# Order of the first loads, place of the latent transposes, first expert copy, and four filler matmuls in a two-layer hybrid decoder step

**Profiler page.** One profiled execution on the slowest core, in us unless ns is written; L12 is line 12 of the kernel. 1 busy time (PEld: TensorE's weight loads), 2 busy tenths in 40 slices (PEclk: granted clock), 3 DMA queues, 4 the chain that ended last, 5 costly groups with the idle time before them and its releaser, 6 DMA issues.

```text
span 1269.0 us, 20124 instructions
## 1 busy us (share of the span) xinstructions
PE 1139.0 (90%) x8158; PEld 877.6 (69%) x8158; DVE 543.8 (43%) x1130; ACT 294.2 (23%) x600; POOL 115.4 (9%) x123
## 2 busy tenths in 40 slices
PE   3999999998999899999399999999999989999950
PEld 3877667666776788888287767775678658888830
DVE  0338266667246211111563815675745541111128
ACT  1322353234211111111131324323431111111110
POOL 0000010132002300000300000112300130000020
PEclk9999999999999999999699997999999979999975
DMA  9394052266605699998840003324652169999953
GB/s 325 120 364 132 21 158 65 84 214 209 259 1 185 223 360 359 369 371 309 280 148 12 1 21 108 112 84 155 209 214 106 42 245 344 351 370 367 352 189 118
DMA packets 72150, 252.33 MB, mean 199 GB/s; under 512 B 9376, under 2 KB 27660, under 8 KB 60556
## 3 DMA queue, kind: packets, MB, share of 16 engines
q1 hardware_dynamic: 54398, 188.12, 41.1%
q0 software_dynamic: 16288, 61.09, 14.3%
q10 hardware_dynamic: 1390, 2.06, 0.5%
HBM read 202.56 MB, written 52.49 MB: 201 GB/s over the span
## 4 chain that ended last, share of the span: by engine, by line
PE 77%; DVE 10%; DMA 6%; issue 3%; ACT 3%; POOL 1%; SPq 0%; DVEq 0%; ACTq 0%
PE PS L1943 18%; PE PS L1545 10%; PE PS L1950 9%; PE PS L1831 6%; PE PS L1495 4%; PE PS L1715 4%; PE PS L1636 3%; PE PS L1653 3%; DVE arena L1160 2%; DMA ring<-in_cache,idx_i 2%; PE PS L1750 2%; PE PS L1935 2%; PE PS L1595 2%; PE PS L1644 2%; PE PS L1692 2%
## 5 line engine op out<-in xcount | busy, mean ns | idle before, releaser
L1943 PEld LDWEIGHTS PS<-arena,ring 128*128 128x128 f32 x2048 | 236.8, 194 | 20.8 <-issue 20.8
L1943 PE MATMUL PS<-arena,ring 128*128 128x128 f32 x2048 | 237.6, 277 | 6.6 <-DVE arena L1411 6.6
L1545 PE MATMUL PS<-xt_mem,ring 128*128 128x288 f32 x640 | 160.2, 413 | 0.0
L1545 PEld LDWEIGHTS PS<-xt_mem,ring 128*128 128x128 f32 x640 | 122.9, 193 | 36.5 <-issue 2.6
L1950 PE MATMUL PS<-ring,arena 128*128 128x512 f32 x256 | 114.8, 592 | 0.0
L1415 DVE TENSOR_TENSOR arena<-arena,PS 128x256 f32<-128x256 f32 x32 | 13.5, 421 | 226.5 <-ACT arena L891 226.5
L610 POOL DMA_INDIRECT ring<-in_cache,idx_i x48 | 45.5, 948 | 475.0 <-PE PS L1545 280.2
L1160 DVE STREAM_TRANSPOSE arena<-ring 128x1280 f32<-128x1280 f32 x48 | 70.3, 1492 | 29.2 <-DMA ring<-in_cache,idx_i 26.5
L1950 PEld LDWEIGHTS PS<-ring,arena 128*128 128x128 f32 x256 | 46.4, 191 | 46.9 <-issue 46.9
L891 ACT ACTIVATE arena<-PS 128x256 f32<-128x256 f32 x32 | 12.3, 384 | 267.1 <-PE PS L1943 267.1
L1715 PE MATMUL PS<-arena 32*64 32x512 f32 x1024 | 59.1, 593 | 2.5 <-DVE arena L1160 2.0
(11 more groups left out here) (331 smaller groups left out, 1599.5 us busy)
## 6 DMA issues: line engine op xcount, KB each, us to landing
ring<-in_w_gate SPq DMA_DIRECT2D x32, 1024.0 KB, 6.8
ring<-in_w_up SPq DMA_DIRECT2D x32, 1024.0 KB, 8.9
ring<-in_w_down SPq DMA_DIRECT2D x32, 1024.0 KB, 8.8
ys<-arena SPq DMA_DIRECT2D x32, 512.0 KB, 9.0
arena<-xs SPq DMA_DIRECT2D x30, 512.0 KB, 9.5
ring<-in_w_in SPq DMA_DIRECT2D x14, 1024.0 KB, 17.5
xs<-zero SPq DMA_DIRECT2D x1, 12288.0 KB, 40.2
ys<-zero SPq DMA_DIRECT2D x1, 4096.0 KB, 51.5
```

The costliest lines, as they stand in the source:

```text
L1545: ins = pe.matmul(PS[:, bank, 0:n], w[:, c, P * j:P * j + P], xT[:, c, lo:lo + n], start=(c == 0), stop=(c == KC - 1))
L1943: ins = pe.matmul(PS[:, 2 + q, C * n:C * n + C], w[:, c, P * (n % 2):P * (n % 2) + P], XET[:, q, c, :], start=(c == 0), stop=(c == KC - 1))
```

**Old kernel.**

| | before |
|---|---|
| time, median of 3 runs | 1273.14 us (1272.76 to 1275.36) |
| the profiled execution, its own time | 1270.95 us |
| its span | 1269.0 us |
| PE busy | 1139.0 us (90%) |
| PE's share of the chain that ended last | 77% |
| DVE, ACT busy | 543.8, 294.2 us |
| mean granted PE clock | 0.953 |
| PE's granted clock, 400 to 410, 410 to 420, 420 to 430 us | 1.00, 0.83, 0.83 |
| PE's granted clock, 1030 to 1040 us | 0.51 |
| DMA in the first 20 us | 0.91 busy, 273 GB/s |
| DMA at 24 to 33 us, slices of 1.5 us | 407 to 432 GB/s |
| landing after issue: constants, x_prompt, x_sample | 4.6, 15.2, 17.8 us |

**Computes.**

```python
for l in range(2):
    proj = x @ w_in[l]                      # 1024 -> 1696 columns
    xa, ga, gb, gc, ub, cq, ckv, kr = split(proj)
    ya = rglru(causal_dwconv(xa)) * gelu(ga)        # scan over time
    yb = gb * causal_dwconv(gc * ub)
    q  = rms_norm(cq) @ w_uq;  ckv = rms_norm(ckv);  kr = rope(kr)
    yc = latent_attention(q, ckv, kr)       # prompt: causal; decode: 4096 cached keys, paged
    x  = layer_norm(ALPHA * x + concat(ya, yb, yc) @ w_out[l])
    # top-1 group of 4, top-2 experts in it; 16 experts of width 256
    x  = layer_norm(ALPHA * x + moe(x))
```

**Patch.** Five things. The x tile 0 goes ahead of the constants and is alone in what PE first waits for; then come two slabs of w_in (the second only its 160 used columns), the rest of x with a semaphore of its own, the parameters, four more slabs and the query weights, all in one queue (before, parameters and query weights were in ACT's queue). The latents are transposed after `project(7)` instead of `project(5)`, with `project(8)` ahead of the w_uk matmuls; ACT's and DVE's copies move accordingly, DVE's behind its scans and second convolution. `xet_copy(0, 0)` on DVE goes ahead of the overflow table. Four matmuls of constants, 128x128 by 128x512, with an output nobody reads, are put in front of four waits of PE. GpSimd waits for the state stores itself, and SyncE no longer does before it goes on.

```diff
+            def w_in_load(l, n):
+                m = KC * 160 if n == 1 else SLAB
+                sp.dma_start(slab(n % RING)[:, 0:m], lay(a["w_in"], l)[:, n, 0:m]).then_inc(ring_loaded[n % RING], 16)
+
+            x_prompt = a["x_prompt"].rearrange("a (t p) d -> p (a t) d", p=P)
+            sp.dma_start(X[:, 0:1, :], x_prompt[:, 0:1, :]).then_inc(x_loaded, 16)
             sp.dma_start(const[:, :], a["const"][:, 0:C_ROW]).then_inc(const_loaded, 16)
-            sp.dma_start(X[:, 0:4, :], a["x_prompt"].rearrange("a (t p) d -> p (a t) d", p=P)).then_inc(x_loaded, 16)
-            sp.dma_start(X[0:64, 4, :], a["x_sample"].rearrange("b s d -> (b s) d")).then_inc(x_loaded, 16)
-            for n in range(RING):
+            for n in range(2):
                 w_in_load(0, n)
+            sp.dma_start(X[:, 1:4, :], x_prompt[:, 1:4, :]).then_inc(x_rest, 16)
+            sp.dma_start(X[0:64, 4, :], a["x_sample"].rearrange("b s d -> (b s) d")).then_inc(x_rest, 16)
+            load_params(sp, 0)
+            for n in range(2, RING):
+                w_in_load(0, n)
+            load_queries(sp, 0)
...
-                sp.wait_ge(out_stored, count(l, out_stored, 16 * 10))
-                sp.sem_inc(states_stored, 1)
...
                 pool.wait_ge(ot_taken, count(l, ot_taken, 4))
-                pool.wait_ge(states_stored, count(l, states_stored, 1))
+                pool.wait_ge(out_stored, count(l, out_stored, 16 * 10))
...
-                if l == 0:
-                    load_params(act, l)
-                    load_queries(act, l)
...
+                for m in range(6, 8):
+                    fm_copy(m)
                 for t in range(TILES):
                     act.wait_ge(kt_made, count(l, kt_made, t + 1))
...
-                for m in range(6, 8):
-                    fm_copy(m)
+                fm_copy(8)
                 for h in range(NH):
...
-                for m in range(8, 10):
-                    fm_copy(m)
+                fm_copy(9)
...
                 gated(1)
 
-                for t in range(TILES):
-                    r = rows(t)
-                    dve.wait_ge(kt_made, count(l, kt_made, t + 1))
-                    dve.tensor_copy(CKT[:, cols(t)], PS[:, 6 + t % 2, 0:r])
-                    dve.tensor_copy(KRT[:, cols(t)], PS[0:ROPE, 6 + t % 2, P:P + r]).then_inc(ckt_ready, 1)
-
                 for j in range(2):
...
                 dve.sem_inc(st_ready, 1)
+
+                for t in range(TILES):
+                    r = rows(t)
+                    dve.wait_ge(kt_made, count(l, kt_made, t + 1))
+                    dve.tensor_copy(CKT[:, cols(t)], PS[:, 6 + t % 2, 0:r])
+                    dve.tensor_copy(KRT[:, cols(t)], PS[0:ROPE, 6 + t % 2, P:P + r]).then_inc(ckt_ready, 1)
...
+                xet_copy(0, 0)
+
                 own.settle()
                 own.link(dve.tensor_tensor(OVT, INC[0:1, 1:NE + 1].unsqueeze(1).to_broadcast([1, OVER, NE]),
...
-                xet_copy(0, 0)
                 h_mul(0, 0)
...
             pe.wait_ge(const_loaded, 16)
-            pe.wait_ge(x_loaded, 32)
+            pe.wait_ge(x_loaded, 16)
...
+                    elif t == 1:
+                        pe.wait_ge(x_rest, 32)
...
                 for m in range(4, 6):
                     project(m)
 
+                for m in range(6, 8):
+                    project(m)
+
                 pe.wait_ge(norm_ready, count(l, norm_ready, TILES + 1))
...
-                for m in range(6, 8):
-                    project(m)
+                project(8)
...
-                for m in range(8, 10):
-                    project(m)
+                project(9)
...
+                def keep_clock():
+
+                    pe.matmul(PS[:, 6, :], ones, const[:, 0:512], start=True, stop=True)
+
...
                 dispatch(2)
 
+                keep_clock()
                 pe.wait_ge(m_ready, count(l, m_ready, 2))
...
+                keep_clock()
                 pe.wait_ge(oh_ready, count(l, oh_ready, 2))
                 pe.wait_ge(x_ready, count(l, x_ready, TILES))
                 dispatch(3)
...
+                keep_clock()
                 pe.wait_ge(xd_taken, count(l, xd_taken, 2))
                 turn_e(XE[:, 0, :], xet_made)
+                keep_clock()
                 g_step(0, 0, 0)
```

More of the change, by code:

```diff
@@ L129, in build @@
         lasting = {}
-        for name in ["x_loaded", "table_loaded", "const_loaded", "xs_zeroed", "zero_ready", "dve_own", "act_own", "held"]:
+        for name in ["x_loaded", "x_rest", "table_loaded", "const_loaded", "xs_zeroed", "zero_ready", "dve_own", "act_own", "held"]:
             lasting[name] = ctx.enter_context(nc.semaphore(name))
         x_loaded, table_loaded, const_loaded = (lasting[n] for n in ["x_loaded", "table_loaded", "const_loaded"])
+        x_rest = lasting["x_rest"]
         xs_zeroed, zero_ready = (lasting[n] for n in ["xs_zeroed", "zero_ready"])
@@ L195, in build @@
         ov_done = sem("ov_done", 1)
-        v_used, out_stored, states_stored = sem("v_used", 5), sem("out_stored", 16 * 10), sem("states_stored", 1)
+        v_used, out_stored = sem("v_used", 5), sem("out_stored", 16 * 10)
         ov_loaded, ov_pe, ov_act, ov_dve, ov_stored = (
@@ L419, in _ @@
         def _(sp):
-            sp.dma_start(const[:, :], a["const"][:, 0:C_ROW]).then_inc(const_loaded, 16)
-            sp.dma_start(X[:, 0:4, :], a["x_prompt"].rearrange("a (t p) d -> p (a t) d", p=P)).then_inc(x_loaded, 16)
-            sp.dma_start(X[0:64, 4, :], a["x_sample"].rearrange("b s d -> (b s) d")).then_inc(x_loaded, 16)
-            def w_in_load(l, n):
-                sp.dma_start(slab(n % RING), lay(a["w_in"], l)[:, n, :]).then_inc(ring_loaded[n % RING], 16)
-            for n in range(RING):
-                w_in_load(0, n)
+            def w_in_load(l, n):
[3 more added lines that the diff above has]
+            sp.dma_start(X[:, 0:1, :], x_prompt[:, 0:1, :]).then_inc(x_loaded, 16)
+            sp.dma_start(const[:, :], a["const"][:, 0:C_ROW]).then_inc(const_loaded, 16)
+            for n in range(2):
+                w_in_load(0, n)
+            sp.dma_start(X[:, 1:4, :], x_prompt[:, 1:4, :]).then_inc(x_rest, 16)
[4 more added lines that the diff above has]
+            load_queries(sp, 0)
             for l in range(DEPTH):
@@ L592, in _ @@
                 sp.dma_start(dst, X[0:rows(t), t, :]).then_inc(x_loaded, 16)
-            sp.wait_ge(x_loaded, 32 + 16 * TILES)
+            sp.wait_ge(x_loaded, 16 + 16 * TILES)
+            sp.wait_ge(out_stored, count(DEPTH - 1, out_stored, 16 * 10))
         @block.gpsimd
@@ L1390, in _, with xet_copy @@
                 own(pick(slot_b[:, :, :], posf, 0, EARLY))
+                def xet_copy(e, q):
+                    dve.wait_ge(xet_made, count(l, xet_made, 2 * e + 2))
+                    dve.tensor_copy(XET[:, q, 4:8, :], v3(PS[:, 1, :], 4)).then_inc(xet_dve, 1)
+                xet_copy(0, 0)
                 own.settle()
@@ L1406, in _ @@
                 own.link(dve.tensor_tensor(w12[:, 1, :], w12[:, 0, :], DG[:, :, 4], ALU.mult))
-                def xet_copy(e, q):
-                    dve.wait_ge(xet_made, count(l, xet_made, 2 * e + 2))
-                    dve.tensor_copy(XET[:, q, 4:8, :], v3(PS[:, 1, :], 4)).then_inc(xet_dve, 1)
                 def h_mul(e, q):
```

**Estimate beforehand.** PE, busy for 90% of the span, was taken to bound the kernel. Start 12.5, latents 2.7, first expert 3 and constants 3.5 us sum to 21.7 us less: 1251.5 us, range 1244 to 1260.

**After the run.** Change in run time: -1.4%.

| | before | after |
|---|---|---|
| time, median (range) of 4 runs each | 1272.95 us (1269.34 to 1275.36) | 1252.77 us (1252.59 to 1256.75) |
| ratio of the times, 95% interval | | 0.9858 (0.9825 to 0.9892) |
| span of the profiled execution | 1269.0 us | 1250.7 us |
| mean granted PE clock | 0.953 | 0.964 |
| PE busy | 1139.0 us | 1143.0 us |

The kernel is 20.2 us faster by the medians, and 18.3 us by the profiled spans. PE is 4.0 us busier, and the eight fillers (four in each layer, about 1.0 us each) are in that; DVE and ACT are busy as long as before. What went is waiting, and time at the lower clock.

The account below looks back on a forecast made before the run.

Parts of the forecast that it names:

- PE sets the end: Whole kernel: PE stays the last engine nearly everywhere behind the changed places, so freed waits reach the end almost whole.
- Start: Kernel start: the second tile's transposes start at 14 to 15 us instead of 27.69 us, 12.5 us less.
- Latents: Latents' transposes: each layer's 2.3 us wait for DVE goes, about 1 us for ACT comes, 2.7 us less for both layers.
- First expert's copy: Before the first expert: PE's 2.83 us wait for DVE's copy falls to about 0.9 us, 3 us less for both layers.
- clock of the fillers: Dispatch and first expert: constant matmuls fill waits at nearly no cost and hold the clock, 3.5 us less for both layers.

**Why the total came out close and its terms did not.**

The main cause of the measured 20.2 us is the start of the kernel, and the place of the latents' transposes is second. With the new load order alone the kernel took 0.9921 (0.9892 to 0.9951) of the time before, and the first of the ten projections started at 44.4 us, where it was 54.3 us in the profile before and 53.2 us in two other kernels with the old order. With the latents turned later alone, the stretch from that projection to the queries took 90.8 us instead of 94.1 us in each layer. In the profiles before and after these are 9.8 us and 6.5 us (3.3 and 3.2 us in the two layers), 16.3 of the 18.3 us by which the spans differ. The remaining 2 us are changes at the first experts (0.3 us slower in layer 0, 1.8 us faster in layer 1) and small differences elsewhere.

PE sets the end: right. It was said that what PE's waits give back reaches the end almost whole. With the new order alone no stretch behind the first loads took longer than in kernels with the old order, so the gain at the start was not taken back.

Start, 12.5 us expected, 9.8 us measured: the step was right and 2.7 us too large. It was reckoned that PE begins near 6 us, that its first tile is done near 14.5 us, and that the rest of x, 4.6 MB with all that is loaded ahead of it, has landed at 14 to 15 us. PE began at 6.5 us. It then waited 2.07 us for w_in, where it had waited 0.69 us for ACT before, and was done with the first tile at 16.0 us. The last part of x landed later still (DMA of the kernel after over the first 60 us, GB/s in slices of 1.5 us, and one of its loads with its time to landing):

```profile
GB/s 0 213 388 296 134 404 417 421 415 423 242 291 211 386 421 421 431 421 410 401 406 283 19 0 0 0 0 0 0 0 104 289 289 328 387 388 380 388 386 388
...
X<-in_x_sample SPq DMA_DIRECT2D x1, 256.0 KB, 14.7
```

The loads up to the last part of x, the decode rows, are 4.77 MB (the 4.6 MB were in units of 1024 KB). The first ten slices add up to 4.67 MB by 15.0 us, so 4.77 MB had moved at about 15.4 us. The load of the decode rows was issued at 3.1 us and landed 14.7 us later, at 17.8 us, 2.4 us behind that; some of what had moved by then belonged to other loads. For the constants, early in the queue, the same lag was 0.9 us. The Trainium skill, "DMA: Bandwidth & Descriptors", section "Queues, rings and completion order", says that completion is not first in, first out for one issuing engine. This trace fits that but does not show it: bytes of later loads moved ahead of this landing, and no later load is seen to complete first.

Latents, 2.7 us expected for both layers: the sign was right, the size was not, 6.5 us. It was said that the wait for DVE goes and that about 1 us a layer for ACT comes. The wait for DVE, 4.6 us in both layers, went, and the waits for ACT grew only from 0.6 to 1.3 us: 3.9 us won. The other 2.6 us, by difference, are the clock behind the wait, which the prediction put at nothing. Before, the 2.3 us of waiting for DVE were followed by projections at a granted clock of 0.84 and 0.81, 33 records in 9.0 us; in the new place the same 33 records took 7.9 us at 1.00. That is 1.1 us in these windows of each layer, and it was in the trace before. The clock does not always fall there: in one of six layers with the transposes in the old place the same wait was followed by full clock, and the stretch from the first projection to the queries took 92.5 us instead of 94.1 or 95.6 us.

First expert's copy (3 us) and clock of the fillers (3.5 us), 6.5 us in all expected: this is the step that failed. The parts came as described. Dispatch of the last two tiles took 3.89 us instead of 5.54 us in layer 0, the first expert 7.38 us instead of 9.01 us, and it started right behind its input. But the second expert then waited 3.7 us instead of 0.9 us in both layers and took 10.26 and 9.01 us instead of 7.38 us, at a granted clock of 0.50 (4.3 us long) and 0.59 (2.6 us long) behind the wait. So of what was won ahead of it, the wait took back 2.8 us in each layer and the clock 2.9 and 1.6 us. From that dispatch to the first down projection the changed kernel took 29.6 and 28.3 us, where the kernel before took 29.3 and 30.1 us: 1.5 us less for both layers.

What stands behind this wait was found by taking it away. GpSimd issues six stores for overflow rows, 7.3 us in all. In the kernel before they were over before the first expert was:

```profile
426.28 0.97 POOL L629 DMA_INDIRECT xs<-X,slot_b  x1 [0.30 <-issue]
...
429.93 0.38 ACT L891 ACTIVATE arena<-PS 128x256 f32<-128x256 f32 x1 [10.38 <-PE PS L1943]
...
431.65 7.38 PE L1943 MATMUL PS<-arena,ring 128*128 128x128 f32 x64 [0.87 <-DVE arena L1411]
```

PE came 15.1 us earlier to the first expert and GpSimd only some 12.4 us earlier to these stores (their last issue starts at 413.85 us instead of 426.28 us), so the first expert ended with stores still in flight. Without the six stores the changed kernel waits 0.88 us before the second expert in both layers, the second expert takes 7.38 us, and the part from dispatch to the first down projection takes 23.9 us in both layers. That is 10.1 us that the change could have had there and did not. With the stores only held until the second expert's input had landed, one layer was as good (23.9 us) and the other was not (32.9 us, a wait of 3.85 us with the input long there). The stores cause the wait; that is shown. By which way they do so, whether they hold back PE's signals or PE itself, is open: ACT and SyncE, both waiting for the first expert's matmuls, went on 3 us after PE's rows of them end. One regularity is in the traces. In six layers the stores ran into the end of the first expert (two each of the changed kernel, of it without fillers, and of the kernel with the copy and the fillers alone), and in all six ACT went on 1.2 to 1.4 us after the row of the last store ended, also where the first expert was slow and the wait therefore only 2.18 us. It is no rule without exception: with the stores held back, in the layer with the long wait, ACT's late copy began 0.6 us before the last store did.

Do fillers keep the clock? More often than not, and not always. The dispatch of the last two tiles, which lies ahead of the moved copy, took 3.9 us in six of eight layers with fillers and in one of eight without; in the others it took 5.5 us or more. With them the stretch from dispatch of the last two tiles to the first expert took 6.7 us in six of eight layers and 9.9 us in two. Without them but with the early copy it took 10.0 us and 6.8 us, and in the six layers with neither, where a wait of 2.0 to 2.8 us for the copy is part of it, 10.4 to 12.2 us. No cost of the fillers is visible, and no gain in the whole time either: the changed kernel without them, at 0.9849 (0.9793 to 0.9905) of the time before, can't be told from the one with them, at 0.9858 (0.9825 to 0.9892). With the copy and the fillers alone the kernel took 0.9937 (0.9910 to 0.9963) of the time before, 4.7 to 11.5 us less, while its rows at the first experts are only 1.8 us shorter than those of kernels with neither; that difference stays open.

So the total of 1251.5 us came near the measured 1252.77 us in good part by luck, because errors met: the latents were 3.8 us too small, the start 2.7 us and the first experts 5.0 us too large. Against the profiled spans the sum is 3.4 us too much (21.7 us expected, 18.3 us there), against the medians 1.5 us. The clock in stretches that no step spoke of cancelled out in these two profiles: the attention stretch took 3.0 us less after the change, the output projection of layer 0 and the dispatch of layer 1 together 3.0 us more.

**What to carry to other kernels.**

A short wait of a busy PE can cost more than itself: read the granted clock of the window right after it, and add the difference to what the wait's removal is worth, as an upper bound, since here the clock stayed up behind the same wait in one layer of six. When PE is made faster at one point, list what other engines still have in flight at that point and how much slack they had before; here GpSimd's overflow stores had 2.7 us of slack against some 5 us won, and the wait and the slow clock behind it gave back 5.7 and 4.4 us in the two layers. Loads put in order of need help even in one queue, but the last of them can land later than its bytes suggest, by 2.4 us here.

**What the runs showed of the hardware.**

The six indirect stores of GpSimd move next to nothing: its queue has 870 packets and 0.00 MB from 1018 to 1027 us in the profile after. Yet beside them ACT, DVE and SyncE got PE's results up to 3 us after PE's rows end, with a releaser that the profile calls remote, one that it could not name. Without the stores ACT and SyncE followed after about 0.2 us.

The granted clock fell to 0.81 and 0.84 behind waits of only 2.3 us on a PE that had been fully busy at 1.00 before, and stayed at 1.00 behind the same wait in one layer of another run. At the second expert it was 0.50 to 0.65 over the first 2.6 to 4.3 us behind waits of 3.7 to 3.9 us, and 1.00 behind one of 2.2 us. The same code kept or lost the clock from one layer or run to the next (dispatch of the last two tiles at 3.9 or 7.1 us in the two layers of one run), and the untouched attention stretch took from 163.1 to 170.3 us.
